# Narrower score products, query gates in one activation, and all input rows broadcast at once, in a two-layer model step

**Trace summary.** How to read it: one execution, slowest core, us unless ns; L and a number is a source line. 1 busy time by engine, 2 the same in 40 slices (tenths; PEclk the granted TensorE clock), 3 DMA queues, 4 the chain that set the end, 5 groups by cost and what they waited for, 6 DMA issues and landing times.

```text
span 1463.0 us, 14558 instructions
## 1 busy us (share of the span) xinstructions
PE 1258.2 (86%) x5864; PEld 612.3 (42%) x5864; DVE 358.4 (24%) x826; ACT 246.8 (17%) x440; POOL 83.7 (6%) x101
## 2 busy tenths in 40 slices
PE   7999999999999876878887898998977677888886
PEld 3688965644543322222322235853323222232232
DVE  2065487522431100010100007451010000010006
ACT  3243643342200000000000003411000000000002
POOL 1000000000000110000000000000000000000000
PEclk9999999999999989899999999899999999999999
DMA  9435666327479999999999999369999999999995
GB/s 346 107 88 164 220 187 205 106 80 318 202 277 425 427 399 421 428 427 426 427 425 427 417 418 388 151 255 403 428 427 427 428 427 429 427 425 427 425 416 229
DMA packets 78638, 492.94 MB, mean 337 GB/s; under 512 B 16973, under 2 KB 21741, under 8 KB 55030
## 3 DMA queue, kind: packets, MB, share of 16 engines
q1 hardware_dynamic: 62160, 449.35, 75.4%
q0 software_dynamic: 13568, 37.03, 7.5%
q10 hardware_dynamic: 2862, 5.91, 1.1%
HBM read 479.75 MB, written 36.56 MB: 353 GB/s over the span
## 4 chain that ended last, share of the span: by engine, by line
PE 50%; DMA 39%; DVE 6%; ACT 2%; issue 2%; ACTq 0%; SPq 0%; DVEq 0%; POOLq 0%
DMA ring<-in_moe_w 36%; PE ps L2204 20%; PE ps L1880 5%; PE ps L2229 4%; PE ps L1873 4%; PE ps L2132 3%; PE ps L2191 1%; PE ps L2303 1%; DMA ring<-y_rows 1%; PE ps L2257 1%; DVE arena L1331 1%; PE ps L2452 1%; PE ps L2170 1%; PE ps L2246 1%; PE ps L1922 1%
## 5 line engine op out<-in xcount | busy, mean ns | idle before, releaser
L2204 PE MATMUL ps<-ring,arena 128*64 128x512 f32 x1920 | 464.8, 640 | 121.3 <-DMA ring<-in_moe_w 119.3
L2204 PEld LDWEIGHTS ps<-ring,arena 128*64 128x64 f32 x1920 | 149.1, 146 | 430.8 <-issue 265.1
L2229 PE MATMUL ps<-ring,arena 128*64 128x512 f32 x896 | 203.8, 607 | 26.9 <-issue 14.1
L1749 DVE TENSOR_TENSOR arena<-arena,ps 128x512 f32<-128x512 f32 x32 | 22.0, 688 | 775.3 <-ACT arena L1168 775.3
L2229 PEld LDWEIGHTS ps<-ring,arena 128*64 128x64 f32 x896 | 74.2, 140 | 137.3 <-issue 124.8
L1873 PE MATMUL ps<-arena,ring 128*128 128x260 f32 x512 | 115.7, 384 | 0.9 <-ACT arena L902 0.9
L1168 ACT ACTIVATE arena<-ps 128x512 f32<-128x512 f32 x32 | 19.1, 597 | 545.6 <-PE ps L2204 545.6
L1873 PEld LDWEIGHTS ps<-arena,ring 128*128 128x128 f32 x512 | 95.9, 190 | 17.1 <-issue 1.7
L1174 ACT ACTIVATE arena<-ps,arena 128x1024 f32<-128x1024 f32 x32 | 35.6, 1113 | 321.1 <-PE ps L2229 301.9
L1880 PE MATMUL ps<-ring,arena 128*128 128x512 f32 x192 | 86.0, 594 | 0.0
L811 POOL DMA_INDIRECT arena<-hn_rows,arena x30 | 30.6, 1022 | 535.3 <-PE ps L2390 485.5
(11 more groups left out here) (313 smaller groups left out, 1015.4 us busy)
## 6 DMA issues: line engine op xcount, KB each, us to landing
ring<-in_moe_w SPq DMA_DIRECT2D x84, 4096.0 KB, 23.3
arena<-in_moe_w SPq DMA_DIRECT2D x12, 2048.0 KB, 17.4
ring<-in_moe_w SPq DMA_DIRECT2D x24, 1024.0 KB, 14.0
ring<-in_w_in SPq DMA_DIRECT2D x6, 2048.0 KB, 20.5
y_rows<-c_zero POOLq DMA_DIRECT2D x2, 4160.0 KB, 17.7
ring<-y_rows SPq DMA_DIRECT2D x8, 1024.0 KB, 17.6
arena<-in_x_prompt SPq DMA_DIRECT2D x8, 512.0 KB, 5.9
ring<-in_w_out SPq DMA_DIRECT2D x2, 2048.0 KB, 9.1
```

The source lines that it names most:

```text
L2204: last = T.matmul(ps[r_, 2 + j, :], xgT[:, k, r_], w[:, k, :], start=(k == 0), stop=(k == KC - 1))
L2229: last = T.matmul(ps[r_, 5 + c, :], hactT[:, k, r_], w[:, k, c * 512:(c + 1) * 512], start=(k == 0), stop=(k == FC - 1))
```

**Old kernel.**

- median of 3 runs: 1469.01 us (1463.97 to 1473.14)
- profiled execution, its own time: 1464.84 us
- its span: 1463.0 us
- TensorE matmul busy: 1258.2 us (86%)
- VectorE busy: 358.4 us (24%)
- ScalarE busy: 246.8 us (17%)
- chain that ended last: PE 50%, DMA 39%, DVE 6%, ACT 2%

**Reference program.**

```python
def hgrn2(q, fpre, i, g, s0, lb, gnorm):
    qf = silu(q)
    f = lb + (1.0 - lb) * sigmoid(fpre)
    logf, kf, vf = log(f), 1.0 - f, i
    # by chunk, with cb = cumsum(logf) inside the chunk:
    inter = einsum('bthk,bhkv->bthv', qf * exp(cb), s)
    decay = exp(where(tril, cb[:, :, None] - cb[:, None, :], -inf))
    scores = einsum('btshk,bshk->btsh', qf[:, :, None] * decay, kf)
    intra = einsum('btsh,bshv->bthv', scores, vf)
    s = exp(cb[:, -1])[..., None] * s + einsum('bshk,bshv->bhkv', kf * exp(cb[:, -1:] - cb), vf)
    o = inter + intra
    return rmsnorm(o, gnorm) * silu(g), s
```

**Change tried.** The score squares of a step become blocks: one of 64x64, two of 32x32, four of 16 columns and four of 32x32 for the inner part, in column tiles of TensorE. The off-diagonal blocks share one 128x128 region of PSUM, cleared once; the inner blocks have another; VectorE masks that one and adds the first, and a single product with the values follows. The query gates, which were an exponential on ScalarE and an addition, a reciprocal and a product on VectorE, become Silu on ScalarE, during the evacuation for head 0 and by one activation for heads 1 to 3; a table set with both logarithm and exponential is loaded by hand. The samples' states are multiplied as 128 moving columns against a 32-column tile that holds one query column, and the result is turned once. All eight input rows are broadcast ahead of the key cache, into eight buffers.

```diff
-    levels = []
-    for n in LEVELS[:-1]:
-        levels.append((s // n == t // n) & (s % n < n // 2) & (t % n >= n // 2))
-    levels.append((s // 16 == t // 16) & (s <= t))
+    mask = (s // 16 == t // 16) & (s <= t)
...
+        qspread = at(20168, HEADS, NB * 32)
+        orows = at(19144, DH)
...
+        def qspread_of(h):
+
+            lo = 20168 + h * NB * 32
+            return at(lo, NB * 33).rearrange("p (b c) -> p b c", c=33)[:, :, 0:1]
...
-        ivb = [at(24776 + 512 * i, AW) for i in range(4)]
+        ivb = [at(lo + 512 * i, AW) for lo in (24776, 9280) for i in range(4)]
...
-        smask = ring[:, RB[1], 3584:4096].rearrange("p (a b) -> p a b", a=4)
+        smask = ring[:, RB[1], 3584:3712]
...
-                sp.dma_start(ivb[b % 4], i_rows[b:b + 1, :].partition_broadcast(P).rearrange("p a d -> p (a d)")).then_inc(iv_in, 16)
+                sp.dma_start(ivb[b], i_rows[b:b + 1, :].partition_broadcast(P).rearrange("p a d -> p (a d)")).then_inc(iv_in, 16)
...
-            for b in range(4):
+            for b in range(NB):
                 spread_rows(b)
             sp.wait_ge(piece_done, upto(UNIT[QA, HEADS - 1]))
             cache("cache_win_k", 0, KEY_SLOTS[0])
-            for b in range(4, NB):
-                sp.wait_ge(snew_ready, b - 3)
-                spread_rows(b)
...
-            PART = {QA: (qT, ACT.Copy), KA: (kT, ACT.Copy), QB: (qbT, ACT.Copy), FB: (fT, ACT.Sigmoid),
+            PART = {QA: (qT, ACT.Copy), KA: (kT, ACT.Copy), QB: (qbT, ACT.Silu), FB: (fT, ACT.Sigmoid),
                     VA: (vtok, ACT.Copy), IB: (ib, ACT.Copy), GB: (gb, ACT.Copy)}
...
-                if c == QB:
-                    if m >= 2:
-                        act.wait_ge(q_ready, m - 1)
-                    cols = slice(half * HALF, (half + 1) * HALF)
-                    nc.scalar.activation(eq[m % 2][:, cols], ps[:, piece % 2, 0:HALF], ACT.Exp, scale=-1.0)
-                    nc.scalar.activation(dst[:, m, cols], ps[:, piece % 2, 0:HALF], fn).then_inc(piece_out, 1)
-                elif c in TURNED_PARTS:
-                    if c == QA and m < 2:
-                        act.wait_ge(q_ready, HEADS - 1 + m)
+                if unit == UNIT[VA, 0]:
+                    act.wait_ge(snew_ready, NB)
+                if c in TURNED_PARTS:
+                    if c == QB and m:
+                        fn = ACT.Copy
                     nc.scalar.activation(dst[:, m, half * HALF:(half + 1) * HALF], ps[:, piece % 2, 0:HALF], fn).then_inc(piece_out, 1)
                 elif m == NT:
...
                 if j == 1:
+                    if h == 0:
+                        nc.scalar.preload_act_table_set("natural_log_exp_and_others")
                     act.wait_ge(f_ready, h + 1)
                     nc.scalar.activation(ldif, fT[:, h, 0:SEQ], ACT.Ln).then_inc(logf_ready, 1)
...
+                if u == STEP0:
+                    act.wait_ge(piece_out, upto(UNIT[QB, HEADS - 1]))
+                    nc.scalar.activation(qbT[:, 1:HEADS, :], qbT[:, 1:HEADS, :], ACT.Silu).then_inc(q_ready, 1)
+                    nc.scalar.preload_act_table_set("natural_log_exp_and_others")
...
-                if u == SAMPLE0 + 4:
+                if u == SAMPLE0 + 5:
                     act.wait_ge(snorm_ready, 2)
                     nc.scalar.activation(sroot, sms, ACT.Sqrt).then_inc(act_step, 1)
+                    nc.scalar.preload_act_table_set("natural_log_exp_and_others")
...
+            V.memset(ps[:, 2, 0:2 * P], 0.0).then_inc(start_step, 1)
...
-                        dve.wait_ge(q_ready, h + 1)
+                        if h:
+                            dve.wait_ge(q_ready, 1)
+                        else:
+                            dve.wait_ge(piece_out, upto(UNIT[QB, 0]))
...
-            def query_gates(h):
-                dve.wait_ge(piece_out, upto(UNIT[QB, h]))
-                e_ = eq[h % 2]
-                link(V.tensor_scalar(e_, e_, 1.0, None, ALU.add))
-                link(V.reciprocal(e_, e_))
-                V.tensor_tensor(qbT[:, h, :], qbT[:, h, :], e_, ALU.mult).then_inc(q_ready, 1)
-
             def state_updated(b):
                 dve.wait_ge(sf_ready, b + 1)
-                if b % 4 == 0:
-                    dve.wait_ge(iv_in, 64 + 16 * b)
+                if b == 0:
+                    dve.wait_ge(iv_in, 16 * NB)
                 for h in range(HEADS):
-                    last = V.scalar_tensor_tensor(stv[:, b, h, :], ivb[b % 4][:, h * DH:(h + 1) * DH], ks[:, h, b:b + 1], stv[:, b, h, :],
+                    last = V.scalar_tensor_tensor(stv[:, b, h, :], ivb[b][:, h * DH:(h + 1) * DH], ks[:, h, b:b + 1], stv[:, b, h, :],
                                                   ALU.mult, ALU.add)
...
             def masked(m):
                 dve.wait_ge(lvl_done, m + 1)
-                V.scalar_tensor_tensor(smask.rearrange("p a b -> p (a b)"), ps[:, 2, :], 3e38,
-                                       masks.rearrange("p a b -> p (a b)"), ALU.min, ALU.mult).then_inc(smask_ready, 1)
+                link(V.scalar_tensor_tensor(smask, ps[:, 2, P:2 * P], 3e38, inner_mask, ALU.min, ALU.mult))
+                V.tensor_tensor(smask, smask, ps[:, 2, 0:P], ALU.add).then_inc(smask_ready, 1)
...
-                V.tensor_tensor(qk, qs, ks, ALU.mult).then_inc(s_ready, 1)
+                V.tensor_tensor(qk, qs, ks, ALU.mult)
+                link(V.memset(qspread, 0.0))
+                for h in range(HEADS):
+                    last = V.tensor_copy(qspread_of(h), qf[:, h, :].unsqueeze(2))
+                last.then_inc(s_ready, 1)
+
+            def sample_rows():
+
+                dve.wait_ge(sample_step, STATES_READ)
+                V.tensor_copy(orows, ps[:, 5, P:2 * P]).then_inc(orows_ready, 1)
...
-                if 0 <= u - UNIT[QB, 1] < HEADS and u != UNIT[QB, 3]:
-                    query_gates(u - UNIT[QB, 1])
                 if u == STEP0:
+                    dve.wait_ge(q_ready, 1)
                     sample_gates()
...
                     pe.wait_ge(smask_ready, m)
-                for j in range(3):
-                    T.matmul(ps[:, 2, j * P:(j + 1) * P], wl[s][j][:, cols], wl[s][j][:, cols], start=True, stop=True)
-                T.matmul(ps[:, 2, 3 * P:4 * P], k16[s][:, cols], q16[s][:, cols], start=True, stop=True).then_inc(lvl_done, 1)
+                else:
+                    pe.wait_ge(start_step, SCORES_CLEARED)
+
+                def block(w_, v_, r, c, n, to=0):
+                    return T.matmul(ps[r:r + n, 2, to + c:to + c + n], w_[:, t * P + r:t * P + r + n], v_[:, t * P + c:t * P + c + n],
+                                    start=True, stop=True, tile_position=(0, r) if n <= 32 else None)
+
+                block(wl[s][0], wl[s][0], 0, 64, 64)
+                for r in range(0, P, 32):
+                    block(wl[s][2], wl[s][2], r, r + 16, 16)
+                for r in range(0, P, 64):
+                    block(wl[s][1], wl[s][1], r, r + 32, 32)
+                for r in range(0, P, 32):
+                    last = block(k16[s], q16[s], r, r, 32, P)
+                last.then_inc(lvl_done, 1)
 
...
                 if t:
                     T.matmul(ps[:, 3, P:2 * P], qc[s][:, cols], state[:, h, :], start=True, stop=False)
-                for j in range(4):
-                    T.matmul(ps[:, 3, P:2 * P], smask[:, j, :], v_, start=(t == 0 and j == 0), stop=(j == 3))
+                T.matmul(ps[:, 3, P:2 * P], smask, v_, start=(t == 0), stop=True)
                 T.matmul(ps[:, 3, 2 * P:3 * P], kdtok, v_, start=True, stop=True).then_inc(o_done, 1)
...
                 for b in range(2 * part, 2 * part + 2):
                     for h in range(HEADS):
-                        T.matmul(ps[:, 5, h * NB + b:h * NB + b + 1], stv[:, b, h, :], qf[:, h, b:b + 1], start=True, stop=True)
+                        T.matmul(ps[32 * h:32 * h + 32, 5, P:2 * P], qspread[:, h, 32 * b:32 * b + 32], stv[:, b, h, :],
+                                 start=(b == 0), stop=(b == NB - 1), tile_position=(0, 32 * h))
                 if part == 3:
                     for h in range(HEADS):
                         T.transpose(ps[:, 5, 32 + h * NB:32 + (h + 1) * NB], ib[0:NB, NT, h * DH:(h + 1) * DH], ident[0:NB, 0:NB])
                     T.matmul(ps[:, 5, 64:96], ones, qk.rearrange("p h b -> p (h b)"), start=True, stop=True).then_inc(sample_step, 1)
+
+            def sample_rows_turned():
+
+                pe.wait_ge(orows_ready, 1)
+                T.transpose(ps[:, 5, 2 * P:3 * P], orows, ident).then_inc(sample_step, 1)
 
             def sample_squares():
```

More of the change, by code:

```diff
@@ L94, in shape_constants @@
                             np.ones((P, NE)), place.reshape(P, -1)], 1)
-    masks = np.concatenate(levels, 1)
     pool = np.zeros((P, 3, len(WINDOWS), P), np.float32)
@@ L110, in shape_constants @@
     return {k: np.ascontiguousarray(v, dtype=np.float32) for k, v in
```

(32 more changed lines are left out.)

**Forecast.** TensorE was taken to bound the mixer from 40 us to its end. 16.5 us less TensorE work and 3 us less idle time were to give a 19 us shift, to 1450 us, between 1441 and 1462.

**After the run.** The changed kernel took 1452.63 us (median of 4 runs, 1447.16 to 1455.68), the kernel before 1466.49 us (median of 4 runs, 1461.99 to 1473.14). The two medians lie 13.9 us apart.

What follows compares the result with a forecast made beforehand.

Steps and rivals of the forecast that it cites:

- TensorE bounds the mixer: From 40 us to the mixer's end everything waits for TensorE, which idles only 2.5 us even between 180 and 200 us.
- One product with the scores instead of four: In each recurrence step, one product with the scores replacing four saves 0.67 us, 10.7 us over 16 steps.
- Narrow score blocks about as cheap as the four squares: Scores in a recurrence step: ten narrow blocks about 0.65 us, the wider one 0.13 us; 0.1 us saved, 1.7 us in all.
- the feared 0.22 us each: Strongest contrary case: non-overlapping narrow blocks cost 2.4 us a step, scores 24 us more, near 1476 us; no separate chance given.
- The samples' states in column tiles: The states' 32 matmuls fall from 6.7 to 2.2 us; with the extra turn 4 us are saved.
- 3 us of idle time gained: TensorE's gaps in the mixer shrink 3 us through dropped reciprocals, no wait for the second four input rows, fewer table loads.
- the 9.32 us: Time during which the states were said to wait for the second four input rows; it was to go away.
- The shift reaches the end: The experts' weights start when the mixer releases the ring, so the whole 19 us should reach the kernel's end.
- faster by over 1%: Outcome for the whole kernel's time, given a chance of 0.66.

**Why the prediction was right, and where a term of it failed.**

The main cause of the gain is TensorE's shorter work in the mixer, and the size of the gain is set by the waits that the faster TensorE runs into. The forecast was 1450 us, some 19 us less, from 16.5 us of TensorE work and 3 us of TensorE idle time; 1452.63 us was measured (ratio 0.9891, 16.0 us less). In the stage of the change, from the forget gates to the output product, TensorE's busy time fell from 253.3 to 236.9 us and its idle time rose from 8.2 to 10.6 us: the stage became 14.1 us shorter. With one wait taken away, by issuing a 4160 KB fill with zeros only after the samples' states had landed, the kernel took 20.6 us less than before (0.986) and the stage 21.5 us. The same later fill in the kernel before changed nothing (1.0001).

- **TensorE bounds the mixer: right.** It was busy for 253.3 of the stage's 261.6 us; its busy time fell, and the output product moved with it, from 308.99 to 296.82 us.
- **One product with the scores instead of four: right.** 0.67 us a step was forecast, 0.66 us was measured between starts.
- **Narrow score blocks about as cheap as the four squares: right.** Forecast was 0.1 us saved a step, measured 0.15 us up to the end of the projection block behind them. Eleven blocks took 0.56 us, 0.05 us each, so the feared 0.22 us each, as for a full matmul, did not come.
- **The samples' states in column tiles: right.** Eight matmuls went from 1.68 to 0.57 us; 4 us was forecast for the 32, 4.2 us measured.
- **3 us of idle time gained: this step failed.** The stage's idle time rose by 2.4 us. The forecast counted the waits that would go and not the one that would come. The load of the samples' states is issued when the query projections end, at about 106 us in both kernels, and lands 21 to 23 us later; TensorE came to it at 128.03 us before, just behind its landing at 127.1 us, and at about 124 us after. It waited 5.43 us, and the granted clock was 0.50 when it went on, which cost another 2.1 us in the next two groups (1.08 for 0.57 us, 5.06 for 3.51 us). With the fill later, idle time was 5.2 us: the 3 us are there once the wait is not. One reading behind the 3 us was off, too: the 9.32 us that the forecast took for the wait on the second four input rows are the time from issue to landing, of which VectorE idled 5.7 us and TensorE, behind it, 1.93 us.
- **The shift reaches the end: right in the main.** 12.2 us had been gained at the output product, 10.5 us at the first expert and 11.7 us at the end of the profiled execution. The 1.7 us between the first two went in one block of the output product, which the change doesn't touch: behind 1.36 us of idle time, the same in both kernels, it took 8.76 us instead of 7.06 us, at a granted clock of 0.57 instead of 1.00. The 8.0 us that the later fill brought at the output product were still 8.0 us at the first expert.

A part of the good total is luck. In the stage, idle time came out 5.4 us and the clock 2.1 us worse than forecast, and TensorE's work at full clock 2.0 us better (18.5 us less, read from the run with the later fill, for 16.5), which together turned 19.5 us into 14.1 us; the range had room for that. That the kernel would be faster by over 1% came true narrowly: 1.09%, with an interval from 0.85 to 1.32%.

The parts don't add. With the score blocks alone the kernel gained 3.4 us, with all but them 6.9 us, with both 16.0 us. Alone, the blocks lost most of their gain to the wait for the fifth input row, for which VectorE idled 8.1 us and TensorE behind it 4.96 us, and to four projection blocks at a lower clock, 6.2 us. With the rows broadcast in two parts, VectorE idled 7.6 us for the fifth row and the faster TensorE 3.67 us behind it: the whole change without the early rows gained 10.1 us. The query gates were worth nothing measurable in it (0.9877 with the old gates, wide interval): with the old gates TensorE idled 5.7 us ahead of the states and no longer for them. What the gates are worth when the states land early was not measured.

That the fill holds the load up is shown by the landing: 22.7 us beside the fill and 10.6 us without it in the changed kernel, 21.0 and 9.8 us in the kernel before. The Trainium skill, "DMA: Bandwidth & Descriptors", section "Queues, rings and completion order", says that a DMA engine takes packets in turn from the queues that have work; these landing times fit that, with the fill on GpSimd's queue and the load on SyncE's, but no run shows the turns themselves. Left open: at full clock, with the later fill, TensorE was busy for 18.5 us less than before, and one recurrence step times sixteen with the states' products makes 17.2 us; where the other 1.3 us went was not traced.

**What to carry to other kernels.**

Before speeding up the engine that bounds a stage, list every transfer whose issue time the change does not move, with its landing, and compare it with the moment at which the faster engine will come to it: a slack of 0.9 us, as here for the states, becomes a wait. Move large transfers that nobody needs yet, such as a fill with zeros, behind the one that is waited for; here that was worth 7.4 us of the stage where TensorE waited, and nothing where it did not. A gap of TensorE costs more than its length where the clock falls in it (2.1 us on top of 5.4 us), and a part tried alone can show little because another wait, or a lower clock, takes its gain: the score blocks gave 3.4 us alone and 9.3 us on top of the rest.

**What was not expected of the hardware.**

After idling 5.43 us TensorE went on at a granted clock of 0.50 (128 to 132 us) and then 0.82 (132 to 136 us); after idling 1.58 us, near 187 us in the same kernel, the clock stayed at 1.00. The Trainium skill, "TensorE: Matmul & The Clock Gate", section "Part 1: The HAM clock gate", calls the half clock the default that activity lifts; the rows behind the 5.43 us agree. The length of the gap alone doesn't tell what follows: behind 1.36 us of idle time near 347 us in the changed kernel the clock was 0.57 (348 to 352 us), behind the same 1.36 us and the same work near 359 us in the kernel before it was 1.00 (360 to 364 us). With the score blocks alone, and nothing else of the change, the clock fell also where TensorE shows no idle time, between 140 and 156 us, which that sentence alone would not lead one to expect; the rows by stretch (length, PE, PEld, DVE, ACT, POOL, granted clock, DMA share, GB/s):

```profile
140.00:144.00 4.00, 4.00 (x48) 3.65 (x47) 2.30 (x6) 1.03 (x3) 0.00 (x0) 0.97 0.00 0
144.00:148.00 4.00, 4.00 (x12) 3.14 (x12) 0.00 (x0) 0.00 (x0) 0.00 (x0) 0.60 0.00 0
148.00:152.00 4.00, 4.00 (x28) 3.64 (x28) 0.42 (x1) 1.18 (x3) 0.00 (x0) 0.82 0.00 0
152.00:156.00 4.00, 4.00 (x17) 3.27 (x16) 0.28 (x1) 0.05 (x1) 0.00 (x0) 0.75 0.00 0
```

What it did just before was the narrow score blocks and eight products of the states with one moving column each. The kernel before, with full squares and the same products, kept 1.00 there, and so did the changed kernel, with the narrow blocks and 128 moving columns. Why the clock fell wasn't tried.
